# x loaded first, the first conditions in two half-width rounds, half a product begun between them, and a gate row summed later

**Profile.** The page is one execution under the profiler, slowest core; times in us unless marked ns, Lnnn a source line. Parts: engine busy times, 40 slices in busy tenths (PEclk is TensorE's granted clock), DMA queues, the critical chain, the costliest instruction groups (busy, mean ns, idle before and its releaser), DMA issues.

```text
span 2276.6 us, 30019 instructions
## 1 busy us (share of the span) xinstructions
PE 2240.7 (98%) x11659; PEld 1833.3 (81%) x11659; DVE 1610.4 (71%) x2374; ACT 1060.0 (47%) x1584; POOL 72.7 (3%) x91
## 2 busy tenths in 40 slices
PE   6999999999999999999999999999999999999998
PEld 3777787877888788888888888888887888888877
DVE  3577798777888777677666566764787545589975
ACT  4343234555543644444444444454555454466644
POOL 1000001110000100000000000000000000000000
PEclk8999999999999999999999999999999999999999
DMA  9999884444688677766755655555434576432243
GB/s 371 338 314 317 298 304 157 147 143 154 222 301 311 217 267 236 242 240 222 258 185 186 200 184 185 185 185 185 160 120 148 185 233 212 154 124 94 94 138 122
DMA packets 280065, 474.56 MB, mean 208 GB/s; under 512 B 7784, under 2 KB 100288, under 8 KB 278928
## 3 DMA queue, kind: packets, MB, share of 16 engines
q1 hardware_dynamic: 276336, 460.35, 60.0%
q0 software_dynamic: 3296, 12.53, 1.6%
q10 hardware_dynamic: 320, 0.13, 0.0%
HBM read 470.89 MB, written 2.10 MB: 208 GB/s over the span
## 4 chain that ended last, share of the span: by engine, by line
PE 94%; DVE 3%; DMA 2%; issue 1%; ACT 1%; SPq 0%; POOLq 0%; POOL 0%; DVEq 0%
PE acc L2018 62%; PE acc L2034 13%; PE acc L2038 7%; PE aux L2526 1%; PE turn L2506 1%; PE acc L2492 1%; DMA raw<-in_w_mod 1%; PE aux L2067 1%; DVE arena L1798 1%; PE turn L2253 1%; DVE wlo L1151 1%; PE turn L2115 1%; PE acc L2268 1%; PE turn L2423 0%; DMA raw<-in_w_o 0%
## 5 line engine op out<-in xcount | busy, mean ns | idle before, releaser
L1151 DVE TENSOR_TENSOR wlo<-raw,whi 128x1024 fp32r<-128x1024 f32 x674 | 820.0, 1224 | 489.9 <-ACT whi L625 484.8
L625 ACT ACTIVATE whi<-raw 128x1024 fp32r<-128x1024 f32 x674 | 711.5, 1059 | 949.7 <-PE acc L2018 679.8
L2018 PE MATMUL acc<-whi,x 128*128 128x512 f32 x2176 | 551.3, 395 | 4.9 <-ACT x L707 2.7
L2018 PEld LDWEIGHTS acc<-whi,x 128*128 128x128 f32 x2176 | 402.8, 188 | 113.6 <-issue 24.3
L2034 PE MATMUL acc<-x,whi 128*128 128x512 f32 x1408 | 356.3, 395 | 0.7 <-issue 0.7
L2018 PE MATMUL acc<-wlo,x 128*128 128x512 f32 x1088 | 292.2, 390 | 0.0
L2034 PEld LDWEIGHTS acc<-x,whi 128*128 128x128 f32 x1408 | 253.4, 189 | 47.1 <-issue 0.9
L2018 PEld LDWEIGHTS acc<-wlo,x 128*128 128x128 f32 x1088 | 204.6, 188 | 43.5
L2038 PEld LDWEIGHTS acc<-x,wlo 128*128 128x128 f32 x1408 | 192.0, 190 | 14.0
L2038 PE MATMUL acc<-x,wlo 128*128 128x256 f32 x1408 | 196.1, 282 | 0.0
L2018 PE MATMUL acc<-whi,hhi 128*128 128x512 f32 x512 | 137.6, 390 | 0.0
(11 more groups left out here) (339 smaller groups left out, 2037.8 us busy)
## 6 DMA issues: line engine op xcount, KB each, us to landing
raw<-in_w_ff SPq DMA_DIRECT2D x128, 1024.0 KB, 5.6
raw<-in_w_mod SPq DMA_DIRECT2D x96, 1024.0 KB, 7.4
raw<-in_w_in SPq DMA_DIRECT2D x64, 1024.0 KB, 5.5
raw<-in_b_w_in SPq DMA_DIRECT2D x45, 1024.0 KB, 5.0
raw<-in_a_w_in SPq DMA_DIRECT2D x36, 1024.0 KB, 4.9
raw<-in_w_o SPq DMA_DIRECT2D x16, 1024.0 KB, 7.5
raw<-in_a_w_out SPq DMA_DIRECT2D x16, 1024.0 KB, 4.9
raw<-in_b_w_out SPq DMA_DIRECT2D x16, 1024.0 KB, 5.1
```

What stands on the lines that cost most here:

```text
L625: act.activation(whi[:, k % 2, on], raw[:, n % 4, on], ACT.Copy).then_inc(hi_ready, 1)
L1151: dve.tensor_tensor(wlo[:, k % 2, on], raw[:, LOAD_OF_UNIT[k] % 4, on], whi[:, k % 2, on].bitcast(F32), ALU.subtract)\
L2018: mm = pe.matmul(acc[:, bank0 + t, :], x[:, tile(kt), t * P:(t + 1) * P], w[:, u % 2, kk], start=kt == k_first and x is hi and w is whi, s ...
```

**Timings so far.**

| what | us |
|---|---|
| median of 3 runs (2277.43 to 2281.2) | 2278.21 |
| profiled execution | 2278.4 |
| its span | 2276.6 |
| PE busy | 2240.7 (98%) |
| DVE busy | 1610.4 (71%) |
| ACT busy | 1060.0 (47%) |

**Reference program.**

```python
mod = (jax.nn.silu(c) @ w_mod[l] + b_mod[l])[:, None, :]
sa, ca, ga, sm, cm, gm = jnp.split(mod, 6, axis=-1)
mod_c = jax.nn.silu(c_ctx) @ w_mod[l] + b_mod[l]
h_c = modulate(x_ctx, norm_attn_w[l], sa_c, ca_c)      # rmsnorm(x, w) * (1 + scale) + shift
h = modulate(x, norm_attn_w[l], sa, ca)
p = h @ w_in[l]                                        # q, k, v, pool input, gate logits
k_c, v_c = from h_c @ w_in[l][:, K_OFF:P_OFF]
x = x + ga * mix                                       # mix = (...) @ w_o
x = x + gm * sq_relu_mlp(modulate(x, norm_mlp_w[l], sm, cm), w_ff1[l], w_ff2[l])
```

**Patch.**

1. SP loads x ahead of everything else. The first eight condition blocks are cut otherwise: each now has 512 rows of 256 columns of shift and the same 256 of scale, loaded as two DMAs of 128x4x256, so that c0 to c3 complete 256 columns of both, and c4 to c7 the next 256.
2. Unit u0 is loaded behind c3, in two DMAs, ahead of c4 to c7 (`CONDITIONS_FIRST` is 4). PE does the first half of its product, 12 matmuls, between the two rounds of conditions, and eight transposes nobody reads (`stay_busy`) ahead of its second half.
3. For the first two pairs of tiles ACT and DVE both read the turned x: ACT rounds straight from PSUM (`round_scaled`), DVE scales the same tile into `mtmp` (`scale_rows`), each on another bank at a time. `scales` also makes the ctx columns at once.
4. ctx is squared half by ACT and half by DVE; its turning moves ahead by half a product on PE; the first builds of quarter 1 (`early`) stand ahead of the split of unit 9 on ACT and DVE.
5. In `wo`, `round_total(3)` and `low_total(3)` move from group 2 to group 3, behind the split of unit 14.

```diff
-CONDITIONS_FIRST = 8
+CONDITIONS_FIRST = 4
...
+LOADED_BEHIND[0] += (CONDITIONS1 - CONDITIONS_FIRST) * ["mod"]
...
+            if kind == "plain" and count["plain"] == 1:
+                for k, signal in ((0, first_half_in), (2, raw_in[n % 4])):
+                    sp.dma_start(raw[:, n % 4, k:k + 2], src.rearrange("(k p) n -> p k n", p=P)[:, k:k + 2]).then_inc(signal, 16)
+                return
+            if kind == "mod" and count["mod"] <= CONDITIONS1:
+                for h, signal in ((0, half_in[n % 4]), (1, raw_in[n % 4])):
+                    sp.dma_start(raw[:, n % 4, :, h * L:(h + 1) * L], src[:, :, h, :]).then_inc(signal, 16)
+                return
...
+            if b < 2:
+                both = a["w_mod"].rearrange("(k p) (h n) -> p k h n", p=P, n=D)
+                load("mod", both[:, 4 * k:4 * k + 4, 0:2, b * L:(b + 1) * L])
+                return
...
+        sp.dma_start(res3, a["x"].rearrange("(t p) n -> p t n", p=P)).then_inc(rows_in, 16)
         for c in range(CONDITIONS_FIRST):
             load_condition()
-            if c == 3:
-                sp.dma_start(res3, a["x"].rearrange("(t p) n -> p t n", p=P)).then_inc(rows_in, 16)
...
-                split(u + 2, 1)
+                early = (quarter, b) == (0, 7)
+                if not early:
+                    split(u + 2, 1)
                 if quarter < 3 and b == LAST_COLUMNS_AT[quarter]:
                     for n in range(2):
                         front_build(4 * (quarter + 1) + n)
+                if early:
+                    split(u + 2, 1)
...
+            if n == 3:
+                round_total(3)
             split(UNIT["wo"] + 4 * n + 3, 2 if n < 3 else 1)
             if n < 3:
                 split_halves(2 * (UNIT["wo"] + 4 * n + 5), 1)
-                if n:
-                    round_total(n + 1)
+                if n == 1:
+                    round_total(2)
...
+            if n == 3:
+                low_total(3)
             block(4 * n + 3)
             if n < 3:
                 block(4 * n + 4)
                 split_halves(2 * (u0 + 5), 1)
-                if n:
-                    low_total(n + 1)
+                if n == 1:
+                    low_total(2)
...
-        for c in range(4):
-            front_condition(c)
+        front_condition(0)
+        front_condition(1)
...
+        front_condition(2)
         pe.wait_ge(normed, T)
         pe.wait_ge(cols_ready, 2)
         front_rows(0)
         front_rows(1)
+        front_condition(3)
+        pe.wait_ge(strips_ready, 1)
+        front_columns(0)
+        multiply(0, 0, 1, 0, 0, tiles=(0, 1), rounded=1)
+        for c in range(4):
+            front_condition(4 + c)
         front_columns(1)
+        stay_busy(8)
```

More of the change, by code:

```diff
@@ L310, in dit_kernel @@
     turn_flat = turn[:, :, :].rearrange("p b n -> p (b n)")
-    raw_in = [sem(f"raw_in{i}") for i in range(4)]
+    half_in = [sem(f"half_in{i}") for i in range(4)]
+    raw_in, first_half_in = [sem(f"raw_in{i}") for i in range(4)], sem("first_half_in")
     hi_ready, lo_ready = sem("hi_ready"), sem("lo_ready")
@@ L691, in front_build @@
             act.wait_ge(turned, n + 1)
-            act.wait_ge((cond_ready, ctx_cond_ready)[rows], quarter + 1)
+            act.wait_ge((cond_ready, ctx_cond_ready)[rows], quarter + 2)
             if n >= 2:
@@ L704, in round_scaled @@
         def round_scaled(n):
-            act.wait_ge(x_scaled, n + 1)
-            act.activation(xhi[:, 2 * n:2 * n + 2, :], v3(mtmp[:, n, :], L), ACT.Copy).then_inc(hi_rounded, 1)
+            act.wait_ge(turned, n + 1)
+            act.wait_ge(cond_ready, n + 1)
+            for k in range(2):
+                kt = 2 * n + k
+                if k:
+                    act.wait_ge(x_scaled, 2 * n + 1)
+                act.activation(xhi[:, kt, :], turn[:, k, n * L:(n + 1) * L], ACT.Identity, scale=scale_x[:, kt:kt + 1],
+                               bias=shift_x[:, kt:kt + 1]).then_inc((x_rounded, hi_rounded)[k], 1)
         def take_product(p):
@@ L711, in take_product @@
             act.activation(front_destination(p), banks(p), ACT.Copy).then_inc(acc_freed, 1)
-        copy_front_condition(0)
+        act.wait_ge(rows_in, 16)
+        for i in range(T):
+            first_squares(i)
         act.wait_ge(setup_turned, 2)
@@ L740, in _ @@
                         front_build(4 * (quarter + 1) + n)
-                if quarter == 0:
+                if early:
+                    split(u + 2, 1)
+                if quarter == 0 and b != 1:
                     take_product(products[-1])
[L743 to L746, removed]
                 if quarter and b == 1:
@@ L1366, in _ @@
                         front_build(2 + n)
+                norm_summed = sum_for_norm(min(sums, 1))
                 if quarter and len(products) == 2:
@@ L1376, in _ @@
                     dve.tensor_copy(modcol[:, :], aux[:, 1, 448:512]).then_inc(norm_taken, 1)
+                early = (quarter, b) == (0, 7)
                 norm_summed = sum_for_norm(max(sums - 1, 0))
+                if early:
+                    for n in range(2):
+                        front_build(4 + n)
                 split(8 * quarter + b + 2, 1)
@@ L1383, in _ @@
                         front_build(4 * quarter + 2 + n)
-                if quarter < 3 and b == LAST_COLUMNS_AT[quarter]:
+                if quarter < 3 and b == LAST_COLUMNS_AT[quarter] and not early:
                     for n in range(2):
@@ L2157, in _, with stay_busy @@
         pe.matmul(turn[:, 1, 0:416], sel[0:1, 0:P], param_row, start=True, stop=True).then_inc(setup_turned, 1)
[L2158 to L2161 removed]
+        def stay_busy(count):
+            for _ in range(count):
+                pe.transpose(acc[:, 3, 0:P], ident[:, :], ident[:, :])
+        front_condition(2)
         pe.wait_ge(normed, T)
@@ L2171, in _ @@
                 pe.wait_ge(acc_freed, p - 1)
-            for part in range(2):
+            for part in range(int(p == 0), 2):
                 hi, lo, k_first = (chi, clo, 0) if rows else (xhi, xlo, 4 * quarter)
@@ L2175, in _ @@
                               rounded=4 * quarter + 2 * rows + part + 1)
+                if (p, part) == (3, 0):
+                    pe.wait_ge(normed, 2 * T)
+                    for n in range(2):
+                        front_rows(2 + n)
             if shared and rows == 0:
                 mm.then_inc(shared_done, 1)
-            if (b, rows) == ((1, 0) if quarter else (3, 0)):
-                if quarter == 0:
-                    pe.wait_ge(normed, 2 * T)
+            if quarter and (b, rows) == (1, 0):
                 for n in range(2):
```

91 lines of the change are left out of this document (54 added, 37 removed).

**After the run.** About level: a run takes 0.29% more time than it did.

The change made the kernel slower: median 2284.77 us against 2277.99 (18 executions of each), ratio 1.0029 with an interval of 1.0023 to 1.0035, that is 5 to 8 us. The forecast was 2280.0, no change that can be measured; the time lies inside the stated range of 2275 to 2285, by 0.2 us. The profiled execution of the change has a span of 2282.9 us against 2276.6, 6.3 us more, and these 6.3 us are looked for here.

What follows compares the result with a forecast made beforehand. PE, busy 98% of the span, bounds the kernel, with the start set by DMA bandwidth up to c7. Terms +0.2 - 0.9 + 2.5 = +1.8 us on 2278.4 give 2280.2, median 2280.0; range 2275 to 2285.

Steps and rivals of the forecast that it cites:

- the sum's +1.8: Whole kernel: start +0.2, end of quarter 0 -0.9, gate row in wo +2.5, together +1.8 us.
- Bytes and small pieces: Start: u0 ahead of c7 adds 2.7 us, 1 KB pieces at 350 GB/s add 2.2; c7 lands at 36.2.
- these pieces would be free: Rival at the start: small pieces cost nothing, c7 lands at 34.0, sum -0.4 us, 2277.8; chance 0.15.
- That leaves over 3 us, so nothing is added: Start: u0's split ends at 29.5, engines run dry only at 33.2, so c7's load is not held up.
- The first half of u0 (...) and the conditions behind it lie under the loads of c5 to c7: Start: PE's 12 matmuls, about 27 to 32 us, and the following conditions are hidden under DMA loads.
- PE asks for each later than that: Behind c7: u1 to u3, ctx and next conditions land 2.7 to 13 us later, before PE asks.
- The start's term, +0.2: End of u0's product: c7 at 36.2 plus a chain of 7.6, against 43.56 before, +0.2 us.
- End of quarter 0: Quarter 1's first product: PE's 0.96 us wait for rounded x goes with the early builds, -0.9 us.
- Gate row: Fourth gate row in wo: PE waits some 2.8 us and gets back 0.3, +2.5 us.
- the rival's mechanism: Gaps at the start (about 37 to 41 us) and in wo: PE's clock falls, some 1.7 us per fall.
- The rival's +5.2: Clock falls at both the start's gap and wo's: +1.8 + 3.4 = +5.2 us, 2283.2; chance 0.16.
- Its own signs of being wrong: Conditions' first half well before 20 us, u1 outside 42 to 46, wo wait outside 1 to 4, clock 0.50 behind both gaps.

Runs made afterwards that it cites:

- e7: The change with u0 split ahead of condition group 0 and 19 short transposes ahead of u0's first half; ratio 1.0024 to the kernel before.
- e9: The change with u0 split early, 19 short transposes ahead of u0's first half, and the gate row put back behind group 2; ratio 1.0014 to the kernel before.
- e12: The change with PE asking for c9 one product later, behind u3's first product; ratio 1.0025 to the kernel before.
- e4: The kernel before with each of its eight first condition loads issued as two DMAs in 1 KB pieces; ratio 1.0015 to the kernel before.
- e5: The change with both halves of u0 rounded by ACT and split by DVE ahead of condition group 0; ratio 1.0026 to the kernel before.
- e6: The change with 19 short transposes filling PE's gap ahead of the first half of u0; ratio 1.0040 to the kernel before.
- e3: The kernel before with only the builds of quarter 1 moved ahead of unit 9's split; ratio 0.9992 to the kernel before.
- e1: The change with the fourth gate row's rounding and rest put back behind group 2; ratio 1.0013 to the kernel before.
- e2: The kernel before with only the move of the fourth gate row in wo; ratio 1.0010 to the kernel before.
- e11: The change without its eight short transposes behind the columns of group 1; ratio 1.0032 to the kernel before.
- e10: The kernel before with quarter 1's builds ahead of unit 9's split and 20 short transposes ahead of the first product; ratio 0.9995 to the kernel before.
- e8: The change with 20 short transposes on PE ahead of the fourth gate row's two matmuls in wo; ratio 1.0028 to the kernel before.

**Why the prediction was right or wrong.**

- **The kind of outcome was wrong, the range held by luck.** No measurable change was the likeliest case, with 0.2% as its bound; it is slower by 0.29%. The time lies 0.2 us inside the upper edge of the range, and only in part for the reason that set this edge (falls of the clock at both gaps, of which one came). In the profiled execution 6.3 us stand against the sum's +1.8: of the 4.5 missing, 3.0 arose at the start and 1.5 are the clock in `wo`.
- **Bytes and small pieces: right.** c7 was to land at 36.2 at 350 GB/s. Where PE was ready and its load held up little or not at all, its matmuls begin at 36.43, 36.39 and 36.54 (e7, e9, e12), with windows at 348. e4 shows the price on the same loads: 2.17 us at c7, priced 2.2. The 512 B of the Trainium skill, "DMA: Bandwidth & Descriptors", section "Specifications", by which these pieces would be free, is contradicted by e4's 348 against 386 GB/s.
- **"That leaves over 3 us, so nothing is added": wrong.** The chain from c3 to u0's split was summed from durations of a PE at full pace, 26.4 for the rounded x and 29.5 for the split. In the profiled execution c0's to c2's matmuls took 1.94 per block, not 1.06, the turning of x between c2 and c3 1.97, and c3 was done at 25.25 in place of 22.6. The split ended at 32.06, c7's load waited for it, and the DMA engines ran dry. Even at 32.06 the split was 1.1 us ahead of the 33.2 at which the sum let the engines run dry; but 10.32 of the 10.5 MB up to c6 had moved by 32 us already, and the sum left out the time from SP's issue to the first bytes (after the drop at 32.5 the rate is back only at 33.5). e12, by chance with a faster PE, gives 26.71 for the product, close to the 26.4 of the sum.
- **"The first half of u0 (...) and the conditions behind it lie under the loads of c5 to c7": wrong.** PE stood 2.49 ahead of it, the clock fell, and 5.4 us of matmuls kept c4 to c7 waiting to 38.4. Either of the two is enough to keep the second half back (e5, e6; in e5 with a part of the edit's own); it came at 42.24 in place of about 41.1.
- **"PE asks for each later than that": wrong.** It was said of the loads behind c7 without adding up the bytes. With 1.9 MB missing, c9 came 1.49 late. PE has so little in hand over quarter 0 that time won is asked back by the next block (c12 in e7, e9, e12). **The start's term, +0.2, measured +1.5 at u1's product, where the prediction read it, and +3.2 at u3's, behind the wait for c9.**
- **End of quarter 0: right**, -0.9 against -1.1 in the change; e3 shows it alone.
- **Gate row: right**, a wait of 2.8 with 0.3 got back against 2.48 and a shift of 2.6, DVE the releaser. e1 and e2 show that it is not covered anywhere later.
- **The clock: the rival's mechanism came at one of its two places.** It fell behind the gap in `wo` (1.5 to 1.6, priced 1.7), not in the gap ahead of the second half, where it falls without the eight transposes (e11). It also fell in a gap the prediction hadn't priced, ahead of the first half. The rival's +5.2 was nearest in size, for another reason. To tell by a gap's length whether the clock falls, as the prediction did with 1.77 and 2.7 us, doesn't hold (last section).
- **Its own signs of being wrong didn't come.** u1 began at 45.1, inside 42 to 46, the wait in `wo` was 2.5, and the clock was not at 0.50 behind both gaps. They watched c7 and u1, and half of the start's loss arose behind u1.

**What to carry to other kernels.**

Where a ring of buffers ties a load to a consumer, a piece of work put between loads must be followed through the consumer, at the pace the engine has in that stretch, and not at its best pace. In a stretch where the DMA engines are full, add up the megabytes that are missing behind a change: the wait shows at the first block that PE has no slack for, here 20 us later, and moving that block only moved the wait (e12). A short gap ahead of matmuls can cost more than its length (here 2.5 us and 1.6 of half-speed work); with transposes that nobody reads ahead of the matmuls the second part was gone, in four traces at the start (e6, e7, e9, e10) and in one in `wo` (e8). In e6 the clock fell one gap later instead, and the run got slower.

**What the runs showed of the hardware.**

- Pieces of 1 KB against 2 KB, same matrix, same queue, engines full in both: 348 against 386 GB/s (e4 and before); eight blocks of 1 MB cost 2.17 us.
- One and the same gap doesn't always bring the clock down. Ahead of the gate row PE stood 2.4 to 2.5 us in six traces: the matmuls behind it ran at half speed in four (the change, e2, e5, e12) and at full speed in two (e7, e11: 13.1 us to the MLP in place of 14.7). Nor does length order the gaps: ahead of unit 12, 2.64 (e7) and 2.27 us (e11) left the clock at 1.00, while half speed followed 1.98 (e1) and 2.08 (e6). The scatter between executions, 4.5 us over the 18 of the change, goes with the clock: the four slowest (2286.4 to 2286.9) are the four with a mean granted clock of 0.996, the fastest (2282.5) is the only one at 0.999. In which gap it fell there, only the profiled execution shows.
- From 13 to 22 us the matmuls of a condition block took 1.94 in the change, and 1.07 from 18 us on in e12, while the granted clock reads 1.00 in both. The column doesn't account for that pace. The Trainium skill, "TensorE: Matmul & The Clock Gate", section "Part 1: The HAM clock gate (the "warmup" mystery)", says that PE's clock is throttled by default and that activity releases it. The doubled durations fit that, the column doesn't, and no run here settles it.
- The wait for unit 12 in `wo` was anything from none (e4, e10) to 2.6 us (e7), with no edit near it. It blurs single spans, which is why positions ahead of it were compared. What sets it is open.
